# Gate projections with standing weights, and a new order of operations around three attention stages

## What was changed

1. The gate weights become the stationary operand, 32 columns of PE at a time (16 of them zeros), four blocks of 128 rows side by side; high and low activations move past them in plain f32, 256 tokens at once, in 16 products. `zw` is no longer split. Each of the four column groups leaves a part of the sum in its own 32 rows; ACT copies those, and two products with `by_32` (made once) add the parts up and turn them to tokens, after the first two blocks of the next projection.
2. Ahead of a mixer DVE makes the low halves of the first two weight pieces between group 0 and group 1 of tile 0, instead of after tile 1's residual sums; a third low half follows at the end.
3. In the last projection before the attention, the first maxima and exponentials come before the last weight halves.
4. In the attention loops the high copies of the values come before the exponentials, and the low copies before the normalising.
5. In the mLSTM loop the gating of the first half (`gated(0)`) comes one step later, after the normalising of the fourth pair; at its end PE turns the last groups between the two output pieces.

```diff
-GATES = {FOX: 0, MLSTM: 2}
+GATES = {FOX: 0, MLSTM: 3}
...
-        zw_hi = sb("zw_hi", [P, KB, 16], F32R)
-        zw_lo = sb("zw_lo", [P, KB, 16], F32R)
+        zw = sb("zw", [P, KB, 32])
+        by_32 = sb("by_32", [P, 32])
+        z_rows = junk[:, 0:S]
...  (ACT, proj)
-                    hi_upto(last + RING - 1)
+                    hi_upto(last + (0 if what == EARLY.get(m) else RING - 1))
                     if after["kind"] == "again":
                         turn(after, 2, 3)
                 if what == EARLY.get(m):
                     for u in range(AHEAD[m]):
                         probs(m, u)
+                    hi_upto(last + RING - 1)
...
                 elif form == "gates":
                     act.wait_ge(gates_made, GATES[m] + 1)
-                    done = nc.scalar.copy(z[:, :, :], ps[:, b0:b0 + 2, 0:16])
+                    linked()
+                    nc.scalar.copy(z_rows, ps[:, b0, 0:S]).then_inc(z_rows_made, 1)
+                    act.wait_ge(gates_made, GATES[m] + 2)
+                    done = nc.scalar.copy(z[:, :, :], ps[:, b0 + 1, 0:32].rearrange("p (t c) -> p t c", t=T))
...  (ACT, mix)
+                    if m != MLSTM and k >= 2:
+                        values_hi(m, k - 2)
                     if AHEAD[m] <= k + 1 < U:
                         probs(m, k + 1)
-                    if m != MLSTM and k >= 2:
-                        values_hi(m, k - 2)
...  (DVE, norms)
                 else:
-                    for t in range(T):
-                        post_tile(post, t)
-                        if t == 1:
-                            lo_upto(p + 1)
-                        pre_tile(s, t)
-                        turn(s, 2 * t, 2 * t + 1)
+                    post_tile(post, 0)
+                    pre_tile(s, 0)
+                    turn(s, 0)
+                    lo_upto(p + 1)
+                    turn(s, 1)
+                    post_tile(post, 1)
+                    pre_tile(s, 1)
+                    turn(s, 2, 3)
+                    lo_upto(p + RING - 1)
...  (DVE, proj)
+                if what == EARLY.get(m):
+                    lo_upto(last)
+                    for u in range(AHEAD[m]):
+                        tops(m, u)
                 lo_upto(last + RING - (after["kind"] != "proj"))
...
-                if what == EARLY.get(m):
-                    for u in range(AHEAD[m]):
-                        tops(m, u)
...  (DVE, mix)
                     if AHEAD[m] <= k + 1 < U:
                         tops(m, k + 1)
-                    if m != MLSTM:
+                    if m == SWA:
                         normalise(m, k)
+                    if m != MLSTM and k >= 2:
+                        values_lo(m, k - 2)
+                    if m in (FOX, REL):
+                        normalise(m, k)
+                    if m == MLSTM and k == 3:
+                        gated(0)
                     if m == MLSTM and k >= 1:
                         hs(k - 1)
-                    if m == MLSTM and k == 2:
-                        gated(0)
-                    if m != MLSTM and k >= 2:
-                        values_lo(m, k - 2)
...  (PE)
+            def z_by_token(m, b0):
+                pe.wait_ge(by_32_made, 1)
+                pe.wait_ge(z_rows_made, 1 + (m == MLSTM))
+                for t in range(T):
+                    ins = nc.tensor.matmul(ps[:, b0 + 1, 16 * t:16 * t + 16], z_rows[:, t * P:(t + 1) * P],
+                                           by_32[:, 0:16], start=True, stop=True)
+                ins.then_inc(gates_made, 1)
...
                 if form == "gates":
-                    for t in range(T):
-                        for kb in range(KB):
-                            ins = three(ps[:, b0 + t, 0:16], *x_blocks(kb, t), zw_hi[:, kb, :], zw_lo[:, kb, :],
-                                        kb == 0, kb == KB - 1)
+                    for n, (first, xs) in enumerate(itertools.product((0, 4), (xt_hi, xt_lo))):
+                        for g in range(4):
+                            ins = nc.tensor.matmul(ps[32 * g:32 * g + 32, b0, 0:S], zw[:, first + g, :],
+                                                   xs[:, first + g, :].bitcast(F32), start=n == 0, stop=n == 3)
                     ins.then_inc(gates_made, 1)
...
+                                if kb == 1 and steps[steps.index(s) - 1]["form"] == "gates":
+                                    z_by_token(m, 4 - b0)
...  (PE, end of the mLSTM loop)
                     out_piece(s["out"], 0)
+                    turn(s, 2, 3)
                     out_piece(s["out"], 1)
-                    turn(s, 2, 3)
```

More of the change, by code:

```diff
@@ L21 @@
+import itertools
 from contextlib import ExitStack
@@ L63 @@
 O_BLOCK = {SWA: 4, FOX: 0, REL: 0}
-GATES = {FOX: 0, MLSTM: 2}
+GATES = {FOX: 0, MLSTM: 3}
 LF_STEPS = 4
 MAX_REL_1 = 256
-N_CONST = 28
+N_CONST = 29
 N_ONES = 5
@@ L231, in program @@
         og_gain = kt[:, 4:8, :].rearrange("p a b -> p (a b)")
-        zw = sb("zw", [P, KB, 16])
-        zw_hi = sb("zw_hi", [P, KB, 16], F32R)
-        zw_lo = sb("zw_lo", [P, KB, 16], F32R)
+        zw = sb("zw", [P, KB, 32])
+        by_32 = sb("by_32", [P, 32])
+        z_rows = junk[:, 0:S]
         z_bias = sb("z_bias", [P, 16])
@@ L314, in program @@
         aug_made = sem("aug_made")
-        zw_split = sem("zw_split")
+        z_rows_made = sem("z_rows_made")
+        by_32_made = sem("by_32_made")
         lf_step = sem("lf_step")
@@ L510, in gate_columns @@
             def gate_columns(m):
-                pool.dma_start(zw[:, :, :], rows(IN_W[m], 0, KB, IN_COL[m, "z"], 16)).then_inc(zw_landed, 16)
+                pool.dma_start(zw[:, :, 0:16], rows(IN_W[m], 0, KB, IN_COL[m, "z"], 16)).then_inc(zw_landed, 16)
                 bias = A["fox_b_f"][0] if m == FOX else A["a_b_gate_2"][0]
@@ L571, in _ @@
             const(nc.gpsimd.memset(a_pad[:, :, :], 0.0))
+            const(nc.gpsimd.memset(zw[:, :, 16:32], 0.0))
             assert n_const == N_CONST, n_const
@@ L584, in _ @@
                     if ahead.get("loads") == MLSTM:
-                        pool.wait_ge(zw_split, 2)
+                        pool.wait_ge(gates_made, GATES[FOX] + 1)
                         pool.wait_ge(lf_made, 1)
@@ L671, in norms @@
             def norms(s):
-                if s.get("loads") in (FOX, MLSTM):
-                    act.wait_ge(zw_landed, 32 * (1 + (s["loads"] == MLSTM)))
-                    nc.scalar.copy(zw_hi[:, :, :], zw[:, :, :]).then_inc(zw_split, 1)
                 p, post = s["piece"], s["post"]
@@ L690, in norms @@
                     else:
-                        turn(s, 0, 1)
+                        turn(s, 0)
                         hi_upto(p + 1)
+                        turn(s, 1)
                     pre_square(s, 0)
@@ L815, in proj @@
                     act.wait_ge(gates_made, GATES[m] + 1)
-                    done = nc.scalar.copy(z[:, :, :], ps[:, b0:b0 + 2, 0:16])
+                    linked()
+                    nc.scalar.copy(z_rows, ps[:, b0, 0:S]).then_inc(z_rows_made, 1)
+                    act.wait_ge(gates_made, GATES[m] + 2)
+                    done = nc.scalar.copy(z[:, :, :], ps[:, b0 + 1, 0:32].rearrange("p (t c) -> p t c", t=T))
                 elif form == "sums":
-                    act.wait_ge(gates_made, GATES[m] + 2)
+                    act.wait_ge(gates_made, GATES[m] + 3)
                     done = nc.scalar.copy(c_rows[:, :], ps[:, b0, 0:S])
@@ L1052, in norms @@
             def norms(s):
[L1053 to L1056, removed]
                 p, post = s["piece"], s["post"]
@@ L1461, in row_masks @@
                 linked()
+                nc.vector.reduce_sum(by_32[:, :], ident[:, :].rearrange("p (g c) -> p c g", g=4), AX_X)\
+                    .then_inc(by_32_made, 1)
             row_masks()
@@ L1680, in proj @@
                 if form == "gates":
-                    pe.wait_ge(zw_split, 2 * (1 + (m == MLSTM)))
-                    for t in range(T):
-                        for kb in range(KB):
-                            ins = three(ps[:, b0 + t, 0:16], *x_blocks(kb, t), zw_hi[:, kb, :], zw_lo[:, kb, :],
-                                        kb == 0, kb == KB - 1)
+                    pe.wait_ge(consts_made, N_CONST)
+                    pe.wait_ge(zw_landed, 32 * (1 + (m == MLSTM)))
+                    for n, (first, xs) in enumerate(itertools.product((0, 4), (xt_hi, xt_lo))):
+                        for g in range(4):
+                            ins = nc.tensor.matmul(ps[32 * g:32 * g + 32, b0, 0:S], zw[:, first + g, :],
+                                                   xs[:, first + g, :].bitcast(F32), start=n == 0, stop=n == 3)
                     ins.then_inc(gates_made, 1)
```

## The computation

```python
def _fox_attention(q, k, v, zf, b_f):             # zf: 16 gate logits per token
    logf = jax.nn.log_sigmoid(zf + b_f)
    c = jnp.cumsum(logf.transpose(0, 2, 1), axis=-1)
    # scores = q.k/sqrt(Dh) + c_t - c_s, causal, softmax, times v

def mlstm_mixer(h, w_in, b_gate, g_head, w_out):  # last 16 columns of w_in: 8 i gates, 8 f gates
    proj = h @ w_in
    ...
    gates = proj[..., 2 * A_QK + 2 * A_V:] + b_gate
    i_log = gates[..., :A_HEADS]
    f_log = jax.nn.log_sigmoid(gates[..., A_HEADS:])
    ...
    hs = hs * lax.rsqrt(jnp.mean(hs * hs, axis=-1, keepdims=True) + EPS)
    hs = jax.nn.sigmoid(o_pre) * hs * g_head
    return hs @ w_out
```

## Baseline

| | |
|---|---|
| time, median of 3 runs | 1706.25 us (1705.95 to 1709.83) |
| time of the profiled execution, and its span | 1710.43 us, 1708.7 us |
| PE busy | 1599.8 us (94%), x9380 |
| DVE busy, ACT busy | 1050.6 us (61%), 823.3 us (48%) |
| mean granted PE clock | 0.97 of full speed |
| chain of waits | PE 83%, DVE 9%, ACT 5%, issue 2% |
| one low half of weights, L990 DVE | 2297 ns, x257 |
| one high half of weights, L622 ACT | 1906 ns, x257 |
| mean DMA rate | 167 GB/s |

### Profiler output for the unedited kernel

How to read it: one execution, slowest core, us unless ns; L and a number is a source line. 1 busy time by engine, 2 the same in 40 slices (tenths; PEclk the granted TensorE clock), 3 DMA queues, 4 the chain that set the end, 5 groups by cost and what they waited for, 6 DMA issues and landing times.

```text
span 1708.7 us, 24087 instructions
## 1 busy us (share of the span) xinstructions
PE 1599.8 (94%) x9380; PEld 1386.4 (81%) x9380; DVE 1050.6 (61%) x1243; ACT 823.3 (48%) x985; POOL 40.8 (2%) x62
## 2 busy tenths in 40 slices
PE   6999895799999999999999998997999989899998
PEld 5888784688888888789788887876888869788887
DVE  5566679566667566654566666554666664665665
ACT  4444544454446444534554444444544544654443
POOL 6000000000000000000000000000000000000000
PEclk9999987899999999989999999999999999999999
DMA  6655542255655555545165564444556556145552
GB/s 220 214 173 196 172 137 86 74 198 173 201 181 186 194 186 183 172 155 189 44 206 188 180 209 135 151 148 136 189 174 206 180 167 201 54 154 191 190 179 98
DMA packets 197253, 284.86 MB, mean 167 GB/s; under 512 B 8816, under 2 KB 149136, under 8 KB 197184
## 3 DMA queue, kind: packets, MB, share of 16 engines
q1 hardware_dynamic: 193488, 271.09, 48.5%
q0 software_dynamic: 3552, 12.28, 2.3%
q10 hardware_dynamic: 144, 0.52, 0.1%
HBM read 282.81 MB, written 1.05 MB: 166 GB/s over the span
## 4 chain that ended last, share of the span: by engine, by line
PE 83%; DVE 9%; ACT 5%; issue 2%; POOL 1%; DVEq 0%; ACTq 0%; POOLq 0%
PE ps L1503 39%; PE ps L1589 21%; PE ps L1592 11%; PE ps L1493 6%; PE ps L1547 3%; DVE w_lo L990 2%; DVE mx L1181 2%; PE ps L1523 1%; ACT w_hi L622 1%; ACT shared L851 1%; PE ps L1792 1%; DVE xn L1012 1%; DVE xt L1049 0%; POOL alibi_b L565 0%; PE ps L1763 0%
## 5 line engine op out<-in xcount | busy, mean ns | idle before, releaser
L990 DVE TENSOR_TENSOR w_lo<-raw,w_hi 128x2048 fp32r<-128x2048 f32 x257 | 589.0, 2297 | 389.1 <-ACT w_hi L622 389.1
L622 ACT CAST w_hi<-raw 128x2048 fp32r<-128x2048 f32 x257 | 488.8, 1906 | 127.1 <-PE ps L1503 59.8
L1589 PE MATMUL ps<-xt,w_hi 128*128 128x512 f32 x1536 | 418.2, 394 | 0.0
L1589 PEld LDWEIGHTS ps<-xt,w_hi 128*128 128x128 f32 x1536 | 265.9, 189 | 38.2
L1592 PEld LDWEIGHTS ps<-xt,w_lo 128*128 128x128 f32 x1536 | 235.5, 189 | 32.4
L1592 PE MATMUL ps<-xt,w_lo 128*128 128x256 f32 x1536 | 244.1, 281 | 0.0
L1503 PE MATMUL ps<-xt,w_hi 128*128 128x256 f32 x1600 | 228.1, 285 | 3.8 <-DVE w_lo L990 3.3
L1503 PEld LDWEIGHTS ps<-xt,w_hi 128*128 128x128 f32 x1600 | 208.1, 193 | 7.6 <-DVE w_lo L990 6.1
L1503 PE MATMUL ps<-w_hi,ht_hi 128*128 128x512 f32 x528 | 163.9, 391 | 0.0
L1503 PE MATMUL ps<-w_lo,ht_hi 128*128 128x512 f32 x528 | 163.2, 390 | 0.0
L1503 PE MATMUL ps<-w_hi,ht_lo 128*128 128x512 f32 x528 | 163.2, 390 | 0.0
(11 more groups left out here) (207 smaller groups left out, 1416.5 us busy)
## 6 DMA issues: line engine op xcount, KB each, us to landing
raw<-in_ffn_w_gate_dram SPq DMA_DIRECT2D x132, 512.0 KB, 4.0
raw<-in_ffn_w_up_dram SPq DMA_DIRECT2D x132, 512.0 KB, 5.0
raw<-in_ffn_w_down_dram SPq DMA_DIRECT2D x132, 512.0 KB, 4.2
raw<-in_fox_w_in_dram SPq DMA_DIRECT2D x24, 512.0 KB, 4.5
raw<-in_a_w_in_dram SPq DMA_DIRECT2D x24, 512.0 KB, 4.6
raw<-in_w_kv_dram SPq DMA_DIRECT2D x16, 512.0 KB, 5.1
raw<-in_ab_w_in_dram SPq DMA_DIRECT2D x14, 512.0 KB, 4.8
gain<-in_norm_g_dram POOLq DMA_DIRECT2D x12, 512.0 KB, 4.1
```

Of the source, the lines that this page charges most:

```text
L622: nc.scalar.copy(w_hi[slot][:, :], raw[slot][:, :]).then_inc(hi_made, 1)
L990: nc.vector.tensor_tensor(w_lo[slot][:, :], raw[slot][:, :], w_hi[slot][:, :].bitcast(F32), ALU.subtract).then_inc(lo_made, 1)
L1589: nc.tensor.matmul(ps[:, GU_LOOP + b, :], w_hi[slot][:, col[b]], xt[:, kb, :], start=kb == 0, stop=False)
```

## On the chip

Faster: a run takes 1.2% less time than it did.

The changed kernel took 1687.4 us (median of 4 runs, 1686.53 to 1689.86) where the kernel before took 1707.33 us beside it: a ratio of 0.9884, 95% interval 0.9867 to 0.9901, or 19.9 us less. The forecast was 1689.5 us.

A forecast was written before the change was run, and what follows sets the result against it. The prediction took PE to bound the kernel where the change acts. Its terms, 8.8 + 3 + 3.4 + 4.5 + 2 - 2 = 19.7 us, less 3 us for other waits, gave 1689.5 us, range 1682 to 1698.

The forecast's parts named there:

- the largest term: Both gate projections: 16 products replace the narrow ones on overlapping column groups, 4.4 us saved each, 8.8 us for two.
- 3 us in all for the clock: Projections behind the gates: if the clock stays up, up to 2.4 us back each time; 3 us counted for both.
- 96 narrow products: Gate projections before the change: these products were said to keep PE busy for 4.4 + 2.0 = 6.4 us.
- reading of the new products: Gates: 0.24 us each on full width, half-width products 0.085 us each, column groups overlap; about 1.5 us a projection.
- FOX and REL attention: Of PE's 9.1 us of waits behind the normalising in FOX and REL, half back, 4.5 us.
- Earlier first maxima: REL: earlier first maxima, together with the turn between the mLSTM's output pieces, give 2 us more.
- 3.4 us and part of 2 us forecast: mLSTM: the 5.9 us wait falls to about 2.5, 3.4 us; the output turn shares 2 us with REL's maxima.
- an unnamed part of 2 us: mLSTM output: the turn between its two pieces, counted with REL's earlier first maxima as 2 us together.
- Low halves ahead of the mixers: Ahead of three mixers: 7 us of waits go, but PE waits for tile 1's rows; 2 us loss counted.

## Looking back

### Why the prediction was right, and where it was not

The time lay inside the forecast, 1687.4 us against 1689.5 with 1682 to 1698, and the largest term, the gate projections, was right in mechanism and nearly so in size. That the whole sum came out was luck: the reordered attention loops cost where a gain was counted, and the start and the SWA mixer gave what was not counted at all.

**The main cause: the gate projections, 12.2 us of the 23.2 between the traces.** They took 6.2 and 5.8 us, as 48 products with 16 moving columns each, and pulled the granted clock down from 1.00 to 0.50 for about 5 us of the next projection. As 16 products with 256 moving columns on four column groups each takes 1.9 us, and the clock stays up. With the gates alone put back the kernel took 1702.2 us, 13 us more by the ratios, and the clock was at 0.50 for 5.3 us again behind the first of them. The forecast said 4.4 us each for the products, the adding up counted in, and 3 us in all for the clock: 11.8 us. Measured, the products became 4.4 and 3.9 us shorter and the projections behind them 1.7 and 2.2 us, though these now hold about 0.5 us for adding up the parts; so the products with that gave about 7.3 us and the clock about 5. The forecast's "96 narrow products" are those of both projections, set against 16 of one; its times are those of one, so the sum does not suffer. Its reading of the new products did err. It took 3.8 us over 16 records for one product each, 0.24 us, but a plain f32 product leaves two records, so one is 0.47 us. (The same holds for the half-width products that it read: 240 records are 120 products, 0.17 us each and not 0.085.) From 16 x 0.24 = 3.8 us it went to 1.5 us with no working shown, an overlap of about 2.5. The four column groups overlap fully, and the two slips nearly cancelled (1.5 us forecast, 1.9 measured); that too was luck. With all 16 products on one column group the projection took 7.1 us and the kernel 1697.6.

**The clock.** The forecast held it open whether the clock would stay up. It does, and not because the stretch is short: with the new products made four times over, 7.1 us, the clock stayed at 1.00 too. It fell while PE was busy without a gap, with the products of 16 columns, in each of the four gate projections of that kind. Whether the few columns, the weight load for each product or the type does it is open.

**FOX and REL attention: plus 4.5 us forecast, minus 4.9 measured.** This is the step that failed. The forecast took PE's 9.1 us of waits for the normalised probabilities and expected half back, with no path worked out. It did not follow the normalising, which the same edit put behind the low copy. The low copy waits for ACT's high copy, that one for ACT's copy of the turned probabilities, that for PE's turning, and the turning for the normalising: a ring of 3.82 us a pair. In FOX, where the kernel before took 3.45, that cost 1.8 us over five pairs; in REL the kernel before took 3.9 and the ring cost nothing against it. PE's wait grew to 17.3 us. The rest of the 4.9 us came ahead of the rings: 1.3 us in FOX and 1.2 in REL at the first pair, from the earlier maxima (below), and 2.0 us at REL's third pair, for which no single cause is shown; about 1.4 us came back at other pairs. With DVE normalising first and ACT in the new order the pair took 3.08 us in FOX and 2.79 in REL, the two attentions took 2.9 and 2.4 us less than in the kernel before, and the kernel 1678.9 us: ACT's half of the edit works, and gives more than the forecast had counted, once DVE's half is left out.

**Earlier first maxima, a gain in REL forecast, a loss measured.** They moved the last weight halves between the projection and the first normalising. With the old order there the kernel took 1683.1 us, 4.6 us less with an interval of about 4, and the traces give 1.0 us in FOX and 1.3 in REL of that.

**mLSTM: 3.4 us and part of 2 us forecast, 5.8 measured.** The mechanism was right. The wait of the fourth pair fell from 5.9 to 2.4 us when the gating of the first half moved behind its normalising, as forecast. The turn between the two output pieces gave 2.4 us, where the forecast had an unnamed part of 2 us: the waits of 1.6 and 0.2 us behind it in the kernel before are gone. About 0.4 us was lost at the first pair. This was read from the two traces and not tested apart.

**Low halves ahead of the mixers: minus 2 us forecast, plus 1.1 measured.** The 7 us of waits did go over to tile 1's rows (2.4 us in FOX), as forecast. But only one low half stands there, since the other is made while the network before still runs, and it fell into 2.9 us in which DVE waited for ACT anyway. This too was read from the traces alone.

**The start: nothing forecast, 6.6 us in the traces.** Ahead of the first network the change also puts ACT's second high half of weights between the first two groups of activations, where it had stood behind both. The list of changes leaves that out, and the forecast had no term for it. In the kernel before PE waits 2.4 us at 22.87 for the second low half, which follows a high half that ACT made only behind the second group of activations. With that exchange alone undone the kernel took 1692.4 us, 5 us more. About 2 of the 6.6 us are not due to it.

**SWA: nothing forecast, 2.4 us in the traces.** In the loop, 2.0 us of it: ACT's high copies of the values come before its exponentials here too, so DVE's low copy and the convolution taps behind it start earlier, and PE's longest wait in that loop fell from 5.5 to 3.5 us. It was read from the traces alone.

### What to carry to other kernels

A matrix product with few output columns can be worth moving to the stationary side, spread over column groups: here 6.2 and 5.8 us became 1.9 each, and the projections behind them, where the clock no longer falls, became 4.0 us shorter together, with the adding up of the parts already in them. When operations of an engine in a software pipeline change places, follow every one that moves back until the loop closes; the edit here opened a ring through the exponentials and the maxima, and closed another through the normalising. Before taking a duration per instruction from a busy time, check how many records one instruction leaves.

### What the runs showed of the hardware

Four column groups of 32 overlap fully: 16 plain f32 products of 256 columns took 7.09 us on one group, and 7.1 / 4 = 1.78 us for each set of 16 when four sets ran over four groups. The Trainium skill, "TensorEngine Tiling (Array Packing)", "Theoretical Speedup", gives up to 4 times for a dimension of 32 or less; this case's traces agree, 7.09 / 1.78 = 4.0.

One plain f32 product of 256 columns takes 0.44 us on 32 columns of the array (7.09 / 16) and 0.47 on all of them (3.8 / 8), so its width in the array makes little difference. The Trainium skill, "FP8 and Floating Point Precision", "TensorE Precision Notes", has four passes through the array for true f32. An estimate from that page is 256 columns four times at 2.4 GHz, 0.43 us, and the trace agrees, 0.44.

With the gates as before, the granted clock fell from 1.00 to 0.50 during a stretch of narrow products in which PE was busy all the time (5.90 of 5.90 us). With all new products on one column group it held at 1.00 through 7 us in which a quarter of the columns worked. Busy time alone does not tell whether the clock will hold. Narrow products are not the only place where it falls: with DVE normalising first, it was at 0.50 from 727.6 to 730.6, with products of 512 columns and PE busy, soon after a wait of 2.45 us.

In the first 35 us the same DVE operation, a low half of 128 x 2048, took 3.98 us in the kernel before and 2.29 with the start of ACT put back, both while POOL ran its selects. The Trainium skill, "SBUF — State Buffer", "SBUF: two separate sides", describes a port pair that a DVE operation with two inputs in SBUF and a GpSimd operation lock against each other for a whole instruction. A longer operation beside POOL fits that; why it was long in one run and not in the other is open, and no run here took POOL's work away.
